# Up and down groups of the feed-forward block in twos, in a decoder layer on 8 cores

**Profiler page.** One profiled execution on the slowest core, in us unless ns is written; L12 is line 12 of the kernel. 1 busy time (PEld: TensorE's weight loads), 2 busy tenths in 40 slices (PEclk: granted clock), 3 DMA queues, 4 the chain that ended last, 5 costly groups with the idle time before them and its releaser, 6 DMA issues.

```text
span 729.3 us, 11492 instructions; the slowest of 8 cores (724.0 to 729.3 us)
## 1 busy us (share of the span) xinstructions
PE 719.2 (99%) x4423; PEld 637.0 (87%) x4423; DVE 443.8 (61%) x725; ACT 397.2 (54%) x589; POOL 169.0 (23%) x222
## 2 busy tenths in 40 slices
PE   8999989999999999999999999999999999999998
PEld 7888979999999888888888888888889899999896
DVE  4699647766675585564554444556877576664541
ACT  4685544454343275766767576657544665554330
POOL 5032543525253300431313132332400000000000
PEclk9999999999999999999999999999999999999999
DMA  8986666453554498668618161826336577755611
GB/s 235 289 254 173 143 219 202 131 151 125 149 155 136 126 306 188 203 159 245 169 35 193 68 173 46 186 53 178 115 118 215 165 251 261 249 173 189 178 54 58
DMA packets 59126, 122.42 MB, mean 168 GB/s; under 512 B 4160, under 2 KB 33088, under 8 KB 57152
## 3 DMA queue, kind: packets, MB, share of 16 engines
q1 hardware_dynamic: 59072, 121.69, 58.0%
HBM read 106.93 MB, written 14.75 MB: 167 GB/s over the span
## 4 chain that ended last, share of the span: by engine, by line
PE 87%; DVE 4%; DMA 3%; issue 2%; ACT 2%; SPq 1%; POOL 1%; DVEq 0%; ACTq 0%
PE banks L122 19%; PE banks L124 19%; PE banks L123 19%; PE banks L2013 4%; PE banks L2015 4%; PE banks L2016 4%; PE banks L1914 3%; PE banks L1928 2%; DMA raw<-in_weights 2%; PE banks L598 2%; DMA p_x_tok<-in_x_tok 2%; PE banks L1883 2%; PE banks L1904 2%; PE banks L1905 1%; PE banks L1935 1%
## 5 line engine op out<-in xcount | busy, mean ns | idle before, releaser
L122 PE MATMUL banks<-w_hi,x_hi 128*128 128x512 f32 (+1 forms) x632 | 222.3, 352 | 2.8 <-DVE p_normed L974 2.0
L124 PE MATMUL banks<-w_hi,x_lo 128*128 128x512 f32 (+1 forms) x632 | 219.9, 348 | 0.0
L123 PE MATMUL banks<-w_lo,x_hi 128*128 128x512 f32 (+1 forms) x632 | 219.4, 347 | 0.0
L122 PEld LDWEIGHTS banks<-w_hi,x_hi 128*128 128x128 f32 x632 | 119.4, 189 | 17.7 <-DVE p_normed L974 2.2
L124 PEld LDWEIGHTS banks<-w_hi,x_lo 128*128 128x128 f32 x632 | 119.2, 189 | 15.3
L123 PEld LDWEIGHTS banks<-w_lo,x_hi 128*128 128x128 f32 x632 | 119.2, 189 | 14.3
L294 DVE TENSOR_TENSOR w_lo<-raw,w_hi 128x1024 fp32r<-128x1024 f32 x48 | 56.7, 1222 | 22.1 <-ACT w_hi L279 21.7
L279 ACT CAST w_hi<-raw 128x1024 fp32r<-128x1024 f32 x48 | 48.1, 1050 | 23.6 <-DMA raw<-in_weights 13.2
L345 ACT CAST x_hi<-x_raw 128x1024 fp32r<-128x1024 f32 x30 | 31.4, 1047 | 35.0 <-PE banks L124 32.0
L1408 POOL TENSOR_TENSOR a_kd<-a_key,a_kd 128x512 f32<-128x512 f32 x14 | 18.0, 1289 | 134.0 <-ACT a_kd L1461 134.0
L299 DVE SCALAR_TENSOR_TENSOR w_lo<-raw,w,w_hi 128x512 fp32r<-128x512 f32 x56 | 39.0, 745 | 10.0 <-ACT w_hi L284 6.3
(11 more groups left out here) (268 smaller groups left out, 1624.0 us busy)
## 6 DMA issues: line engine op xcount, KB each, us to landing
raw<-in_weights SPq DMA_DIRECT2D x99, 512.0 KB, 5.7
x_raw<-in_x_t SPq DMA_DIRECT2D x30, 512.0 KB, 5.6
p_x_tok<-in_x_tok SPq DMA_DIRECT2D x16, 512.0 KB, 6.3
keys<-p_turned SPq DMA_DIRECT2D x16, 512.0 KB, 5.5
a_cb<-gate_sums SPq DMA_DIRECT2D x8, 1024.0 KB, 7.0
kst<-keys SPq DMA_DIRECT2D x14, 512.0 KB, 6.9
values<-p_v_stage SPq DMA_DIRECT2D x16, 256.0 KB, 4.6
a_v_raw<-values SPq DMA_DIRECT2D x4, 1024.0 KB, 13.0
```

The costliest lines, as they stand in the source:

```text
L122: nc.tensor.matmul(out, l_hi, r_hi, start=first, stop=False)
L123: nc.tensor.matmul(out, l_hi, r_lo, start=False, stop=False)
L124: return nc.tensor.matmul(out, l_lo, r_hi, start=False, stop=last)
```

**Starting point.**

- median of 3 runs: 730.35 us
- the profiled execution's own time: 731.03 us
- its span on the slowest core (core 5): 729.3 us
- spans of the 8 cores: 724.0 to 729.3 us
- PE busy (matmuls): 719.2 us, 99%
- DVE (VectorE) busy: 443.8 us, 61%
- ACT (ScalarE) busy: 397.2 us, 54%
- DMA, mean: 168 GB/s
- TensorE's share of the chain that ended last: 87%

**Task.**

```python
x = x + concat(o_a, o_b) @ w_out
h2 = rms_norm(x, norm2_w)
u = relu(h2 @ w_up)            # 1024 -> 4096
x = x + (u * u) @ w_down       # 4096 -> 1024
```

**Change tried.** The order on TensorE becomes up 0, up 1, down 0, down 1, up 2, up 3, down 2, down 3 and so on to up 6, up 7, down 6, down 7, and the list of weights follows it. The cuts of five last products are gone; in their place the last matmul of down 1, down 3 and down 5 is in two halves of 256 columns. ScalarE's and VectorE's programs are the same text as before, over the new list.

```diff
--- before.py
+++ after.py
@@ -49,12 +49,9 @@
 SAME = {HF: HF0}
 FF_COL = 3584
 FC = DFF // BANK
-UP = [OUT1 + 1] + [OUT1 + 2 * f for f in range(1, FC)]
-DOWN = [OUT1 + 3 + 2 * f for f in range(FC - 1)] + [OUT1 + 2 * FC]
+UP = [OUT1 + 1 + 4 * (f // 2) + f % 2 for f in range(FC)]
+DOWN = [g + 2 for g in UP]
 GROUPS = OUT1 + 1 + 2 * FC
-WHOLE, HALVES, UNEVEN = (0, BANK), (0, BANK // 2, BANK), (0, 3 * BANK // 4, BANK)
-LAST_CUTS = {0: (WHOLE, WHOLE, HALVES), 1: (WHOLE, WHOLE, UNEVEN), 2: (WHOLE, HALVES, WHOLE), 3: (HALVES, HALVES, HALVES),
-             4: (WHOLE, UNEVEN, HALVES)}
 PAIRS = DT // 2
 EXTRA = 1
 SLOTS = PAIRS + EXTRA
@@ -122,6 +119,16 @@
     nc.tensor.matmul(out, l_hi, r_hi, start=first, stop=False)
     nc.tensor.matmul(out, l_hi, r_lo, start=False, stop=False)
     return nc.tensor.matmul(out, l_lo, r_hi, start=False, stop=last)
+
+
+def halved_last(nc, out, l_hi, l_lo, r_hi, r_lo, first, last):
+
+
+    nc.tensor.matmul(out, l_hi, r_hi, start=first, stop=False)
+    nc.tensor.matmul(out, l_hi, r_lo, start=False, stop=False)
+    for half in (slice(0, BANK // 2), slice(BANK // 2, BANK)):
+        m = nc.tensor.matmul(out[:, half], l_lo, r_hi[:, half], start=False, stop=last)
+    return m
 
 
 def bcast(row, n):
@@ -2018,12 +2025,6 @@
                 if ds[-1] == DT - 1:
                     m.then_inc(c.up_ready, 1)
 
-        def split_product(out, stationary, moving, cuts):
-
-            for at, end in zip(cuts, cuts[1:]):
-                m = nc.tensor.matmul(out[:, at:end], stationary, moving[:, at:end], start=False, stop=False)
-            return m
-
         def down(f_group):
             g = DOWN[f_group]
             last = f_group == FC - 1
@@ -2035,16 +2036,10 @@
                 t, k = QUARTERS[j]
                 tok = slice(t * P, (t + 1) * P)
                 c.wait_lo(pe, g, i)
-                if (i, j) == (HT - 1, len(QUARTERS) - 1) and f_group in LAST_CUTS:
-                    l_hi, l_lo = (u[:, f_group % 2, i, tok] for u in (u_hi, u_lo))
-                    r_hi, r_lo = (w[:, CW * i + k, 0:BANK] for w in (c.hi(g), c.lo(g)))
-                    split_product(out_ps[t, k], l_hi, r_hi, LAST_CUTS[f_group][0])
-                    split_product(out_ps[t, k], l_hi, r_lo, LAST_CUTS[f_group][1])
-                    m = split_product(out_ps[t, k], l_lo, r_hi, LAST_CUTS[f_group][2])
-                    continue
-                m = three_pass(nc, out_ps[t, k][:], u_hi[:, f_group % 2, i, tok], u_lo[:, f_group % 2, i, tok],
-                               c.hi(g)[:, CW * i + k, 0:BANK], c.lo(g)[:, CW * i + k, 0:BANK], f_group == 0 and i == 0,
-                               last and i == HT - 1)
+                product = halved_last if f_group % 2 == 1 and f_group < FC - 1 and (i, j) == order[-1] else three_pass
+                m = product(nc, out_ps[t, k][:], u_hi[:, f_group % 2, i, tok], u_lo[:, f_group % 2, i, tok],
+                            c.hi(g)[:, CW * i + k, 0:BANK], c.lo(g)[:, CW * i + k, 0:BANK], f_group == 0 and i == 0,
+                            last and i == HT - 1)
                 if last and i == HT - 1:
                     m.then_inc(down_last, 1)
             if not last:
@@ -2153,10 +2148,14 @@
         turn_inputs(3)
         up(0, range(HT // 2, HT), range(DT // 2))
         up(0, range(HT), range(DT // 2, DT))
-        for f_group in range(1, FC):
+        up(1)
+        down(0)
+        down(1)
+        for f_group in range(2, FC, 2):
             up(f_group)
-            down(f_group - 1)
-        down(FC - 1)
+            up(f_group + 1)
+            down(f_group)
+            down(f_group + 1)
 
 
 def build(nc, inp, out):
```

**After the run.** Change in run time: +0.6%.

The kernel with groups in twos takes 734.57 us, the median of 4 runs (734.02 to 735.7), against 730.39 us before: a ratio of 1.006 with a 95% interval of 1.0047 to 1.0072. It is slower by 4.2 us, which is 0.6%. The profiled execution took 735.7 us, with a span of 734.0 us on core 4.

The account below looks back on a forecast made before the run. The prediction took TensorE as the bound, its matmuls following without a hole. It summed 730.35 before + 3.8 of waiting - 0.2 given back = 733.95, forecast as 734.0 us, range 731.6 to 735.8.

Parts of the forecast that it names:

- The size of the wait: Ahead of down 1: TensorE idle from 583.69, down 0's end, to 587.49, when up 1's low part is finished; 3.8 us.
- the chain which sets the wait: Cut of weights after its 4.33 us DMA wait, first ReLU at 582.17, low part at 587.49; independent of the changed order.
- TensorE should stand idle, 3.8 us, once: Ahead of down 1: one wait of TensorE for up 1's activations, the only loss added to the time, 3.8 us.
- What the rest gives back: From first up group to last down group: fewer borders and fewer cut products give back 0.2 us in all.
- Later groups in twos: Pairs after down 1 should not stall: up 3's low weights finished at 600.05, while up 3 would begin at 609.29.
- Which core ends last: Terms added to the time before, with down 0 running from 572.79 to 583.69; the end of the kernel stays the same.

**Why the prediction was right.**

It forecast 734.0 us, with 731.6 to 735.8 as its range; 734.57 us was measured. The direction and the cause were right. The size of the loss was not: the wait was put a little too small, the half clock of TensorE behind it (1.2 instead of 2.4 GHz) was left out, and the gain elsewhere was too small as well. The core that ended last also reached this part earlier than the prediction assumed. That these errors cancel in part is luck.

The main cause: TensorE waits once, ahead of down 1, for the low part of up 1's activations. ScalarE and VectorE treat up 1's activations only after cutting the weights two places on, and that cut waits for its DMA (4.68 us on the core that ended last). With up 2 no longer between down 0 and down 1, nothing covers the lateness. The wait was 1.95 to 4.03 us by core, and on the core that ended last about 2.6 us of half clock followed it. With up 1's activations put ahead of that cut and nothing else changed, the wait was gone and the kernel took 730.55 us, against 730.56 us of the kernel before.

Point by point:

- The size of the wait. The prediction said 3.8 us, from a core on which down 0 ended at 583.69 and the low part at 587.49. It was 4.03 us on the core that ended last, by the profile's idle time; counted from start to start, as the prediction did, down 1 began 586.29 - 582.11 = 4.18 us late. That the chain which sets the wait does not change with the order held: a cut of weights at the same place in the list, a DMA wait ahead of it (4.33 us before, 4.68 us after), and the ReLU behind it.
- What follows the wait. The prediction took the wait for the whole loss. The term "TensorE should stand idle, 3.8 us, once" was undersized: after it the granted clock was 0.50 on five of the eight cores, for about 3.5 us on four and 5.3 us on the one that ended last, and down 1's matmuls started 0.43 us apart. What came behind the wait took 2.86 us on the core that ended last, of which 0.28 us stood there on cores without the half clock too. With 12 matmuls that nobody needs put into the wait, down 1's matmuls started 0.23 us apart from the second on, on every core, and the kernel took 733.05 us, 1.5 us less. The Trainium skill, "TensorE: Matmul & The Clock Gate", Part 1 (The HAM clock gate), says that the half clock is the resting state of the array and that activity lifts it; by that rule, an idle stretch can cost more than its own length. The trace agrees: 0.427 us for 512 columns is 1.2 GHz, after the idle stretch and nowhere else near it. On three cores with waits of 1.95, 2.62 and 2.95 us no fall showed, while one with 2.76 us had it, so the length of the wait does not decide it alone; in the kernel with all last matmuls whole, a core with a wait of 1.99 us had the fall and one with 2.67 us had not.
- What the rest gives back. The prediction put it at 0.2 us, for fewer borders and cuts. It was 0.65 us on the core that ended last, and 0.4 of it lay in a place that the prediction did not look at: in the kernel before, up 7 was the one up group behind a down group without a cut matmul in its last product, and took 11.30 us where others took 10.90. With all last matmuls whole in the new order, each two up groups took 22.61 us instead of 21.78, so the halved matmul ahead of an up group keeps the quick pace there. Without it the pace alone costs 3 x 0.83 = 2.5 us; the kernel took 739.29 us, 4.7 us more, and the rest of that stays unexplained.
- Later groups in twos. The prediction said that they would not stall. They did not: in the changed kernel no core waited again after down 1. With up 2 left between down 0 and down 1, as before, and groups in twos only from there on, TensorE had no wait at all, and the kernel took 730.21 us.
- Which core ends last. The prediction added its terms to one core, the latest of the profiled execution before, where down 0 started at 572.79. After, the core that ended last started down 0 at 571.21, 1.58 us earlier. So the spans differ by 4.03 + 2.86 - 0.65 - 1.58 = 4.66 us, beside 734.0 - 729.3 = 4.7 measured. The prediction summed up 3.6 us. The new order cost the core that ended last 4.03 + 2.86 - 0.65 = 6.2 us, and an earlier start of down 0, ahead of which the change moves no group, took 1.6 us off it.

Still open: why a matmul cut in halves sets the pace of the 192 matmuls behind it. The runs show that it does, not by what. Open too is why the clock fell on some cores and not on others with as long a wait.

**What to carry to other kernels.**

An engine that never waits may be covered by a neighbour: before two stages are moved together, look when the data of the second is really ready, and not only whether there is a wait today. Where readiness hangs on a queue of other work (here a cut of weights that waits for DMA), moving the small urgent work ahead of it can take the wait away, as it did here: 730.55 us instead of 734.57. It did not make the kernel faster than the old order. Reckon an idle stretch of TensorE with the half clock that may follow it, here about 2.6 us behind a wait of 4.0.

**What the runs showed of the hardware that was not expected.**

- The pace of matmuls with 256 columns depends on what stands ahead of them. Behind a down group whose last matmul of 512 columns is in two halves they start 0.1134 us apart for the whole group or two; behind one whose last product has no cut matmul, 0.1177 us. For two groups that is 21.78 and 22.61 us, on all eight cores. It need not be the last matmul: behind a down group in which only the last but one was in halves, an up group also took 10.90 us.
- From the start of down 0 to the last matmul a core takes the same to within 0.01 us on all eight (152.88 to 152.89 before, 152.23 with up 1's activations put ahead of the cut of weights), while the moment at which it starts down 0 differs by 5 us between cores (567.41 to 572.79 before). So in these two kernels the cores' differences in span come almost wholly from earlier stages.
- Twelve matmuls whose product nobody reads, put into the wait, shortened the kernel by 1.5 us: the clock stayed at its upper level, and down 1 took 10.93 to 11.06 us on every core.
